# Moving own-token weight blocks between the tiles of a streaming-encoder block, and taking out idle products

## The diff under test

It replaces the merge order, some choices of engine, the order of the input steps with its products of zeros, and sets two counts of `keep_busy` to zero (12 products ahead of the last chunk's output, 4 ahead of the branch projection). The amount of all other work stays. Counted in the two strings, the own-token steps ahead of the n-th m step are: 130th 55 before and 59 after, 140th 77 and 82, 150th 89 and 97, 160th 106 and 122, 170th 111 and 124, 180th 123 and 131, 190th 137 and 137.

```diff
-STATS_BY = "DDDA"
+STATS_BY = "DDDD"
 XHAT_BY = "ADDA"
-TAP_BY = "AADDDAAAAAAAAAAA"
-TRI_BY = "ADDDDDDDDD"
+TAP_BY = "AAADDDAADAAAAAAA"
+TRI_BY = "DDADDDDDDD"
-BUSY_O, BUSY_Y, BUSY_MERGED, BUSY_MIX, BUSY_NORM = 12, 4, 0, 6, 8
+BUSY_O, BUSY_Y, BUSY_MERGED, BUSY_MIX, BUSY_NORM = 0, 0, 0, 6, 8
-INPUT = "s0 s1 x0 t0z30 a01 a00 x1 s2 t1 a10 a11 h1 h0 x2 t2z1 s4 a20z1 l1 a21z4 m0z2 h2 w0 m1 l2 w1 x4 t4 a40 h4 l4 s3 l0 w2 x3 p00 p01 w3 t3 a31 a30 b0 h3 p10 p11 c00 C l3 I c10 w4 b1"
+INPUT = "s0z4 s1 x0 t0z30 a01 x1 s2 t1 a00 a10 a11 h1 x2 t2z1 h0 a20z1 s4z1 l1 a21z4 m0z2 h2 w0 m1 l2 w1 x4z1 t4 a40 h4 l4 s3 l0 w2 p00 p01 x3 w3 t3 a31 a30 b0 p10 h3 l3 p11 c00 b1 C w4 c10 I"
-ORDER = "m4 f m f m f m f m3 f m f m f2 m3 f m4 f3 m2 f m3 f m f2 m f m f2 m ...
+ORDER = "m5 f m2 f3 m f m3 f m f2 m3 f m4 f2 m3 f2 m2 f2 m f2 m f3 m f m2 f m ...
```

More of the change, by code:

```diff
@@ L269, in late_steps @@
     return todo + [("mix", LN2), ("norm2", 0), ("norm2", 1)]
-ORDER = "m4 f m f m f m f m3 f m f m f2 m3 f m4 f3 m2 f m3 f m f2 m f m f2 m f m f2 m4 f m f m14 f m6 c2 m c m3 c m2 c2 m2 c3 m i m2 c5 m2 f m5 c3 m i c m2 f2 m2 f i2 f m i f i c m i m3 c m2 c f i c f m i m c i4 m2 c i c m c m c f c2 m i m c m c m f m c m f c2 i4 c m2 f m2 c m c m f i m2 c i m f m2 i c2 i c f t i c i m2 f m c i m3 c m t c i c2 m i c f i2 f t m2 i c m2 f i c m2 t c i f c m i f c2 m f m i f i m i m2 c m f i f5 t f m i2 m f m i m f i f c f2 t i f2 i f2 c i2 f t c m f i f m c m i m f2 c f i f3 c m i f2 c i m f m f i c m i c i t m f c f m c f i m i2 c f m f m t c m2 c f2 i f3 m c i c f2 m t c m i c2 m f2 i c t i m2 i t c f i f c f3 c2 f2 c f3 i3 t2 f5 t2 m2 t m2 t m t m2 t f m f3 m5 f m4 i m3 i m f3 m f3 m2 f6 i m4 f3 m2 f m3 f3 m2 f i f2 m f4 m2 f3 m4 f m f3 m f m f m f3 m2 f m f5 m2 f3 m f5 m f7 m2 f2 m f3 m3 f5 m f m f m f2"
+ORDER = "m5 f m2 f3 m f m3 f m f2 m3 f m4 f2 m3 f2 m2 f2 m f2 m f3 m f m2 f m2 f m f2 m9 f m13 c m c2 m c m4 c3 m c m2 f i c m2 c5 m7 c f c2 m2 i c m3 f i2 f2 m i f i c m i m3 c m2 i c f i c i f m i m i f m i m i c2 m c2 m2 i c m c m c2 m i f2 i m c m c i c2 m i m4 c2 i f m c m2 i m c f m i c i m c2 i t f i m c2 m2 i m c f m3 t c4 i m f i3 f t m f m i c m c i m f m2 t c i c m i f c f2 c m i f m i m4 i c f3 i c t f3 m i f i f3 m i c f2 m f3 i c f2 m i f2 i m i t f t c f i f3 m i f2 m f m i f m f c i c f m i f c f i m f c m c f i m t i c f2 c f m c f i m f2 c i f m2 i c f t m f m f i m f c f m i f i f c m f2 t i2 c f m i f c2 f c f t i f m2 c t f3 c f c f2 c f i f3 c f3 t f i f t f2 i2 f t m2 t2 m2 t m t m2 t f m f m13 i f3 m i f2 m2 i f2 m8 f m3 f3 m f2 m f m f2 m4 f m f3 m f m f m f3 m2 f m f5 m2 f2 m f5 m f6 m f3 i m2 f2 m3 f m f8 m f2 m"
 def plan():
```

## The program it belongs to

```python
h = _layernorm(concat(lead, metas, x), ln_in_g, ln_in_b)
proj = h @ w_in + b_in                      # aq ak av | gq gk gv gz gb ga | mga mgb
ya = _sliding_window_sink_attention(aq, ak, av, sinks)
# gated DeltaNet
qkv = silu(_causal_depthwise_conv(concat(gq, gk, gv), conv_w))   # 4 taps
for each chunk:                             # state s is carried on
    v_new = u_i - w_i @ s
    o     = q_i @ s + a_i @ v_new
    s     = s * gl + k_i.T @ v_new
yb = norm(o) * silu(z)
merged = sigmoid(mga) * (ya @ w_branch_a) + sigmoid(mgb) * (yb @ w_branch_b)
h = _layernorm(ALPHA * h + merged @ w_out + b_out, ln1_g, ln1_b)
gate, up = split(h @ w_ffn_in)
h = _layernorm(ALPHA * h + (silu(gate) * up) @ w_ffn_out, ln2_g, ln2_b)
```

## Where the time went without the edit

| what | value |
|---|---|
| median of 3 runs | 398.58 us (398.54 to 399.16) |
| the profiled execution | 397.46 us, span of its slowest core 395.6 us |
| spans of the 8 cores | 392.1 to 395.6 us |
| PE busy | 368.8 us (93%) |
| DVE, ACT, POOL busy | 206.3, 166.1, 25.1 us |
| moved by DMA | 84.16 MB, 213 GB/s mean |
| PE share of the chain that ended last | 65% (DVE 20%, DMA 7%) |

### Profiler output for the unedited kernel

One profiled execution on the slowest core, in us unless ns is written; L12 is line 12 of the kernel. 1 busy time (PEld: TensorE's weight loads), 2 busy tenths in 40 slices (PEclk: granted clock), 3 DMA queues, 4 the chain that ended last, 5 costly groups with the idle time before them and its releaser, 6 DMA issues.

```text
span 395.6 us, 7331 instructions; the slowest of 8 cores (392.1 to 395.6 us)
## 1 busy us (share of the span) xinstructions
PE 368.8 (93%) x2861; PEld 279.8 (71%) x2861; DVE 206.3 (52%) x454; ACT 166.1 (42%) x429; POOL 25.1 (6%) x34
## 2 busy tenths in 40 slices
PE   6669999999999899998999999999999999999972
PEld 5659999779999889896989466664566663334641
DVE  2875459636778999999454333445164140000003
ACT  3467589779585422244455345744100002111000
POOL 0113000140303000000000000020011000000000
PEclk9567999999999989998799999999999999999998
DMA  6951315213134333328997699999999999999981
GB/s 181 322 175 47 108 64 189 69 53 108 55 108 161 109 104 107 108 69 221 307 320 231 198 305 321 333 297 329 263 330 319 341 330 326 297 348 330 338 261 30
DMA packets 24481, 84.16 MB, mean 213 GB/s; under 512 B 2816, under 2 KB 3712, under 8 KB 24448
## 3 DMA queue, kind: packets, MB, share of 16 engines
q1 hardware_dynamic: 24288, 83.57, 65.4%
q10 hardware_dynamic: 160, 0.13, 0.1%
HBM read 83.42 MB, written 0.26 MB: 212 GB/s over the span
## 4 chain that ended last, share of the span: by engine, by line
PE 65%; DVE 20%; DMA 7%; ACT 3%; issue 3%; SPq 1%; DVEq 0%; ACTq 0%
PE ps L1069 24%; PE ps L989 13%; PE ps L1249 9%; DMA more_h<-in_wstream 5%; DVE cacc L1863 4%; DVE lane_x L2027 3%; DMA xin<-in_xseq 3%; DVE lane_tmp L2024 2%; PE ps L1228 2%; DVE lane_n L2015 2%; PE ps L1184 2%; PE ps L1034 2%; PE ps L1082 2%; PE ps L1097 1%; DVE U L1912 1%
## 5 line engine op out<-in xcount | busy, mean ns | idle before, releaser
L989 PE MATMUL ps<-hT,whi 128*128 128x264 f32 x512 | 102.2, 298 | 0.0
L989 PEld LDWEIGHTS ps<-hT,whi 128*128 128x128 f32 x512 | 82.2, 196 | 1.1 <-issue 0.8
L989 PE MATMUL ps<-hT,low_wst 128*128 128x264 f32 x256 | 74.6, 291 | 0.0
L989 PEld LDWEIGHTS ps<-hT,low_wst 128*128 128x128 f32 x256 | 49.7, 194 | 0.0
L1863 DVE SCALAR_TENSOR_TENSOR cacc<-cbuf,col,cacc 128x528 f32<-128x528 f32 x48 | 36.8, 768 | 6.1 <-ACT cacc L1469 4.6
L1838 DVE TENSOR_TENSOR low_wst<-wst,whi 128x1024 fp32r<-128x1024 f32 x16 | 19.9, 1247 | 15.5 <-ACT whi L1398 15.3
L1579 ACT ACTIVATE stage<-ps 128x512 f32<-128x512 f32 (+1 forms) x13 | 7.1, 544 | 48.0 <-PE ps L1069 47.9
L1462 ACT ACTIVATE cbuf<-ps,col 128x264 f32<-128x264 f32 x26 | 12.4, 477 | 30.8 <-PE ps L989 30.8
L2072 DVE TENSOR_TENSOR hid<-sgate,ps 128x256 f32<-128x256 f32 (+1 forms) x6 | 2.4, 399 | 42.8 <-ACT sgate L1595 42.8
L1034 PE MATMUL ps<-tail,wst 128*128 128x68 f32 (+1 forms) x80 | 15.2, 331 | 4.0 <-DMA wst<-in_wstream 3.4
L1398 ACT ACTIVATE whi<-wst 128x1024 fp32r<-128x1024 f32 x17 | 17.8, 1055 | 1.4 <-PE ps L1020 1.4
(11 more groups left out here) (347 smaller groups left out, 704.9 us busy)
## 6 DMA issues: line engine op xcount, KB each, us to landing
wst<-in_wstream SPq DMA_DIRECT2D x45, 512.0 KB, 6.5
more_h<-in_wstream SPq DMA_DIRECT2D x32, 512.0 KB, 11.9
more_kv<-in_wstream SPq DMA_DIRECT2D x22, 512.0 KB, 10.5
more_u<-in_wstream SPq DMA_DIRECT2D x11, 512.0 KB, 10.4
more_work<-in_wstream SPq DMA_DIRECT2D x10, 512.0 KB, 16.6
more_kdec<-in_wstream SPq DMA_DIRECT2D x8, 512.0 KB, 8.6
more_att<-in_wstream SPq DMA_DIRECT2D x6, 512.0 KB, 13.5
more_xd<-in_wstream SPq DMA_DIRECT2D x4, 512.0 KB, 14.7
```

Of the source, the lines that this page charges most:

```text
L989: mm = nc.tensor.matmul(dst, w, v[:, k, at:at + n], start=start and m == 0, stop=stop and m == 2)
```

## Timing with the edit

Run time went down by 1.3%.

The change made the kernel faster: 394.28 us (393.56 to 394.33, 4 runs) against 398.87 us (398.54 to 399.22, 4 runs), a ratio of 0.9872 with a 95% interval of 0.985 to 0.9894, so 4.6 us less. The forecast was 396.6 us, 2.0 us less. In the profiled executions the slowest core is core 6 both times, 395.6 us before and 392.4 us after; the other cores went from 392.1 to 395.5 us down to 388.3 to 391.8 us.

The account below looks back on a forecast made before the run. The prediction took the weight stream to bound the end, with TensorE close behind. It counted 1.0 us from the stream and 1.5 us of TensorE, yet took about 2.0 off 398.6 us: 396.6 us, range 392 to 401.5 us.

Parts of the forecast that it names:

- what sets the end: At the end of the kernel, the weight transfers finish last, with TensorE idling only 2.4 us in 380 to 388 us.
- the hole would fill: In 210 to 220 us, weight transfers fall to a 0.56 share; earlier free slots should largely fill these 4.4 us.
- Taken at 1.0 us: Gain from the weight stream ending earlier, at most 2.4 us, counted as 1.0 us because it must hold over the tail.
- 1.5 us of TensorE: TensorE's saving: 1 us of idle time filled in the tile stretch and 0.5 us for the removed idle products.
- The cap of 2.4 us on the stream: A transfer stream ending earlier gives at most 2.4 us, TensorE's idle time in 380 to 388 us, unless TensorE's work shortens.
- The 1 us of idle time: In the tile stretch, 140 to 180 us, 1 us of TensorE's 3.05 us idle time was estimated to be filled.
- 0.5 us for the idle products: Removed products at 295.65 us run 2.88 us but cover a wait for the last normalisation, so they count 0.5 us.
- The rival: Later last tile opens slots late; TensorE idles at lower clock in the chunk chain: 401.5 us; chance of slower 0.31.

## Looking back

### Why the prediction was right in direction and wrong in size

**The main cause.** The new order moves own-token blocks of 512 KB from inside the chunk chain to a place ahead of it. Worked through step by step, the order has used 33 instead of 27 blocks ahead of the first product with the state in the first chunk, and 43 in both kernels ahead of the 190th tile or chunk step, in the third chunk. With this early part of the order alone the kernel took 399.32 us against 404.17 us, 4.85 us less; with only the rest of the new order 404.92 us, no gain. It helps twice. The slots of the six blocks come free earlier, so 318 instead of 243 GB/s flow in 200 to 220 us and the last block lands 3.3 us earlier on the slowest core (384.1 instead of 387.4 us), 4.5 us in the mean of the eight. The early part alone does this too: the DMA share of 210 to 220 us is 0.99 to 1.01 on all cores, against 0.50 to 0.69 before and 0.51 to 0.77 with only the rest of the order. And TensorE is ahead: the first chunk's first product starts at 190.1 instead of 188.9 us, 1.1 us later, and the first product that updates the state 4.3 us later (209.8 instead of 205.5 us), yet the last such product starts at 245.3 instead of 248.4 us, 3.1 us earlier, and at 245.1 us with the early part alone. Both times the first chunk's first product waits for VectorE's triangular inverse, so the blocks ahead of it run while VectorE sets the pace. From 100 to 250 us TensorE idles 3.3 instead of 5.1 us, 1.8 us less; what the rest of the 3.1 us is made of was not separated.

**Right: what sets the end.** The forecast said that the weight stream ends last with TensorE only 2.4 us behind it. In the profiled executions before and after, all eight cores end with the last block's transfer. After the change that takes 18.09 us from its issue on the slowest core, and TensorE idles 4.2 of the 20 us ahead of 380 us. With the lower late clock of the later experiments this was not so: there TensorE set the end on the slowest core.

**Right: the hole would fill.** The share of 210 to 220 us was 0.56, and 200 to 220 us is at 1.00 now. The forecast did not see what the slowest core gives back: 1.1 MB in 180 to 200 us (214 instead of 271 GB/s) and 1.2 MB in 240 to 280 us, where the share falls to 0.89. The other windows up to 300 us bring 1.6 MB, so the 1.5 MB gained in the hole are 0.8 MB in the end.

**Wrong: the sum, in both terms.** "Taken at 1.0 us" was the worth of the stream; measured on the slowest core it is 3.3 us. "1.5 us of TensorE" was what TensorE would save; it reached the feed-forward blocks 7.1 us earlier. The cap of 2.4 us on the stream was therefore no cap, since TensorE moved out of the way by more than the stream did, and the last block lands 3.3 us earlier in place of at most 2.4. Of the 7.1 us, 2.1 us are there at the last chunk's first output product (279.2 instead of 281.3 us), and 5.1 us when the normalised output is turned (293.4 instead of 298.5 us). The 1 us of idle time that was to be filled in the stretch of the tiles, 140 to 180 us, was not: TensorE idles 2.9 us there after and 3.05 us before. The two terms also add up to 2.5 us, where the forecast took off 2.0.

**Wrong: 0.5 us for the idle products.** These are the 16 products of the identity that the change takes out. They ran 2.88 and 1.09 us on the path, and the forecast took them as cover for a wait for the last normalisation. That holds in the old order: taken out alone there, the kernel took 405.76 us against 405.59 us, with TensorE idle instead and its granted clock at 0.51 right behind. It does not hold in the new order, where own-token blocks stand in the same wait: put back there, the products cost 4.3 us (397.92 against 393.66 us) where TensorE sets the end. The new order of the last chunk and the removal each measured at nothing when made alone in the kernel before (404.92 against 404.17 us, and 405.76 against 405.59 us). With the early part in, the rest of the change is worth 5.7 us in one set, 399.32 to 393.66 us: 1.4 us for the rest of the order with the input order and the choices of engine (399.32 to 397.92 us), then 4.3 us for the removal. The input order and the choices of engine measured at nothing in the old order (405.61 against 405.59 us) and at 1.0 us in the new one, within the spread of the runs (400.27 to 399.25 us). That the removal pays because the blocks fill its place is argued from the traces: the removal with the early part and the old last chunk was not run, nor was the new last chunk with the removal and without the early part.

**A wrong unit.** The forecast counted steps, 97 instead of 89 ahead of the 150th tile or chunk step and 122 instead of 106 ahead of the 160th. A step of the early own-token list is mostly one eighth of a block, one of the later list mostly a whole block. In blocks of every kind the 16 steps more ahead of the 160th are 33 against 27, and only blocks free slots.

**The rival did not come.** The feared way to slower was a last tile that ends ten blocks later and leaves TensorE idle in the chunk chain; its last product started at 180.0 instead of 178.2 us on core 6, and TensorE was busy 40.00 of 40.00 us in 200 to 240 us.

**What stays open.** The parts were not run with the full late clock. There, where the stream sets the end on all cores, the traces argue that the idle products are worth less than 4.3 us, since TensorE waits for the last block anyhow; it was not measured. Where the products were put back, cores 4 to 7 lost 3.2 us too, and these had ended with the transfer without them. The 3.2 us of the profiled slowest core and the 4.6 us between the medians are both measured; the former is one execution.

### What to carry to other kernels

When two limits end within 2 to 3 us of each other, price a change on both and do not cap one by the slack of the other before checking how far the change moves that one too. Filler work that also frees buffers belongs where another engine sets the pace, ahead of a dependent chain, and not in it; count it in buffers freed and not in steps. Products that only keep TensorE busy cost nothing where nothing real stands in the wait (405.76 us without against 405.59 us with them), and are plain work where it does (4.3 us): look at them again with every move that fills their place.

### What the runs showed of the hardware

The same change is worth 4.6 us in one measurement and 10.5 us in another. In the first the granted clock of 300 to 380 us was 1.00 on all eight cores, before and after, and the feed-forward projection took 7.02 us for eight blocks; in the other it was 0.81 to 0.95 from 320 to 380 us and up to 8.56 us on the slowest core, and there the end passed from the transfers to TensorE. A wait of TensorE with 2.2 idle us in a window of 5 us was followed by a granted clock of 0.51 in the next window. Idle time alone does not foretell it: in the kernel after TensorE of core 6 idled 1.73 and 1.75 us in the two windows of 5 us ahead of 380 us, in waits of at most 0.7 us, and its granted clock stayed at 1.00.
